# A decoder layer on one core: five float32r matmuls per k-tile where there were six, with the low part in a PSUM bank of its own

## The chip, the cores and the metric

The kernel runs on one core of one Trainium2 chip. The metric is the device time of one execution in microseconds (us), of which the median over repeated runs counts. In the profile the engines are PE (TensorE matmul), PEld (TensorE weight load), DVE (VectorE), ACT (ScalarE), POOL (GpSimd) and SP (SyncE, which here only issues DMA transfers). TensorE's clock has two levels, 1.2 and 2.4 GHz; the profile's PEclk is the share of 2.4 GHz that was granted.

## What is computed

One layer of a hybrid decoder over 512 prompt tokens and 8 sample tokens (520 columns in all), width 1024, feed-forward width 2816. Cut to what matters here:

```python
proj = rmsnorm(x) @ w_in                       # eight parts of 1024 columns; ga, gb are the last two
out_a = hgrn2(...) @ w_pa                      # first token mixer
out_b = (gelu(ly) * rglru(...)) @ w_pb         # second token mixer
merged = sigmoid(ga) * out_a + sigmoid(gb) * out_b
x = x + rmsnorm(merged @ w_o)
gate, up = split(rmsnorm(x) @ w_fi, 2)
x = x + rmsnorm((silu(gate) * up) @ w_fo)
```

## The kernel before

Everything is held transposed: 128 channels on the partitions, the 520 tokens (T) along the columns, `TH` = 260 being half of them. A **unit** is one output tile of 128 channels: weights of 128 input channels (a **k-tile**) by 128 outputs, times the activations' 520 columns, added up over 8 k-tiles (22 in the last projection, in four units of 6, 6, 5 and 5).

For float32 precision the product is made of three float32r products. Weights are split into a high part `wh` (a rounded copy, made by ACT, L358) and a low part `wl` (what is left, made by DVE, L720); activations are held in `acts` as a high slot xh and a low slot xl. `ktile` (L1217) issues six matmuls of 260 columns per k-tile: wh by xh, wh by xl and wl by xh, each for the two halves of the tokens. All six go into the two PSUM banks of `proj` 0 or 1 (units alternate), so that a bank holds the finished sum of its half. Each matmul loads its own weights.

The order of work on an engine is written out by hand, and engines meet at semaphores. `unit_done` counts units that PE has finished, `hi_ready` and `lo_ready` the weights' parts, `proj_free0/1` the times that a pair of PSUM banks was read out. The weights' parts have two buffers: `prep` on ACT and then on DVE makes them for unit u+2 after unit u has ended, while PE works on unit u+1. SP's queue brings weights into `raw`, four units deep.

The stages in order of time: HGRN2 (8 quads of units, with the mixer's own matmuls woven between k-tiles), RG-LRU (4 quads, with the gates' matmuls `gate_sums` into the PSUM tiles `pr` and `pi`), **merge** (`mix`: 8 quads; units 0 and 2 make the gates from xn, units 1 and 3 the branches), **output projection** (8 units), norm and **FFN in** (11 quads; the first two units are run together as `first_pair`, as the norm gives out its tiles), **FFN out** (8 outputs of four units), last norm.

In the merge, ACT takes the sigmoid straight out of PSUM (L606) and DVE multiplies it with the other unit's PSUM (L1075, L1082). In the output projection and FFN out, ACT squares and scales out of PSUM (L637/L638, L694/L695). In FFN in, DVE scales the gate out of PSUM (L1161) and multiplies the up part out of PSUM (L1170). The last steps of RG-LRU stand on the in-order engines among the first steps of the merge: ACT reads the last gates out of `pr` and `pi` (L529, L530), prepares weights, takes the first sigmoid (L606), and only then copies the last tile of the RG-LRU branch (L517), whose low part DVE makes (L986, semaphore `d_hl`).

The functions that the change touches, with those that call them:

Of the kernel before, what the change touches and what calls it, by code (L numbers as in the profile page):

```python
# [35 lines left out]

Q_HG, Q_LRU, Q_MIX, Q_OUT, Q_FFI, Q_FFO = NH, NH // 2, KT, 2, FT // 2, KT
# [5 lines left out]
G_FFO = G_FFI + Q_FFI  # L68

# [29 lines left out]
def hybrid_decoder(nc, x_prompt, x_sample, state_hgrn, state_lru, state_conv, norm_mix_pre, norm_mix_post,  # L99
# [3 lines left out]
    with ExitStack() as ctx:  # L103
# [39 lines left out]
        XN, OA, GB, MG, HN, HD = (0, 8), (16, 24), (32, 40), (48, 56), (0, 8), (16, 16 + FT)  # L143
# [204 lines left out]
        def _(eng):  # L348
# [253 lines left out]
            def branch_gate(j, part):  # L602

                eng.wait_ge(E("unit_done"), j * 4 + 4 * G_MIX + 2 * part + 1)
                eng.wait_ge(posted(1), j * 2 + 2 * G_MIX - 1 + part)
                act(halves(U(2 * part)), proj(0), AF.Sigmoid).then_inc(posted(0), 1)  # L606

            def mix(j):
                u0 = j * 4 + 4 * G_MIX

                if not isinstance(j, int):
                    prep(u0 + 2, 2)
                    branch_gate(j, 0)
                prep(u0 + 3, 3)
                prep(u0 + 4, 0)
                branch_gate(j, 1)
                prep(u0 + 5, 1)
                eng.wait_ge(E("d_mb"), j + 1)
                act(hi_of(MG, j), U(3), AF.Copy).then_inc(E("a_mhi"), 1)
# [12 lines left out]
            for i in range(Q_OUT):  # L632
                for s in range(4):
                    u = i * 4 + 4 * G_OUT + s
                    eng.wait_ge(E("unit_done"), u + 1)
                    eng.wait_ge(E("d_acc"), i * 4 + s - 1 if s else i * 4)
# [3 lines left out]
                    prep(u + 2, (s + 2) % 4)  # L640
            inverse_rms(0, 0)
# [18 lines left out]
            eng.wait_ge(E("d_gate0"), 1)  # L660
            act(U(1), U(0), AF.Sigmoid).then_inc(E("a_sgate"), 1)
            eng.wait_ge(E("d_hid0"), 1)
# [3 lines left out]
            def ffi(i):  # L666
                u0 = i * 4 + 4 * G_FFI
                for jj in (1,) if isinstance(i, int) else range(2):
                    j = i * 2 + jj
                    prep(u0 + 2 * jj + 2, (2 * jj + 2) % 4)  # L670
                    eng.wait_ge(E("d_slr"), j)
                    eng.wait_ge(posted(0), j + 2 * G_FFI + 1)
                    act(U(1), U(0), AF.Sigmoid).then_inc(E("a_sgate"), 1)  # L673
                    prep(u0 + 2 * jj + 3, (2 * jj + 3) % 4)
                    eng.wait_ge(posted(1), j + 2 * G_FFI + 1)
                    act(hi_of(HD, j), U(3), AF.Copy).then_inc(E("a_hhi"), 1)  # L676
# [5 lines left out]
            def ffo(i, last):  # L682
                for jj in range(2):
                    j = i * 2 + jj
                    for s in range(4):
                        u = i * 8 + 4 * G_FFO + 4 * jj + s
                        if not (last and jj == 1 and s >= 2):
                            eng.wait_ge(E("unit_done"), u + 1)
                            prep(u + 2, (s + 2) % 4, KSPLIT[(s + 2) % 4])
                    eng.wait_ge(E("unit_done"), u + 1)  # L690
                    if isinstance(i, int) and j == 0:
                        eng.wait_ge(E("d_hlo"), FT)
                    eng.wait_ge(E("d_acc"), j + (KT - 1))
                    act(halves(X(1 + jj)), proj(jj), AF.Square).then_inc(E("a_osq"), 1)  # L694
                    act(halves(U(j) if isinstance(i, int) else tmp[:, bass.ds(j * T, T)]), proj(jj), AF.Copy,  # L695
                        scale=PRM(j + R_FPOST)).then_inc(posted(jj), 1)
# [9 lines left out]
            act(extra[0:NB, 0:D].rearrange("p (a k) -> p a k", a=2), pr[0:NB, :, :], AF.Copy).then_inc(E("ys_ready"), 1)  # L706
# [3 lines left out]
        def _(eng):  # L710
# [358 lines left out]
            def mix(j):  # L1069
                u0 = j * 4 + 4 * G_MIX  # L1070
                if not isinstance(j, int):
                    prep(u0 + 2, 2)
                eng.wait_ge(posted(0), j * 2 + 2 * G_MIX + 1)
                eng.wait_ge(E("unit_done"), u0 + 2)
                tt(halves(U(1)), proj(1), halves(U(0)), MUL).then_inc(posted(1), 1)  # L1075
                prep(u0 + 3, 3)
                prep(u0 + 4, 0)
                eng.wait_ge(posted(0), j * 2 + 2 * G_MIX + 2)
                eng.wait_ge(E("unit_done"), u0 + 4)
                eng.wait_ge(E("d_mlo"), j)  # L1080
                eng.wait_ge(E("a_mhi"), j)
                tt(halves(U(3)), proj(1), halves(U(2)), MUL).then_inc(posted(1), 1)  # L1082
                prep(u0 + 5, 1)
                eng.wait_ge(posted(1), j * 2 + 2 * G_MIX + 2)
                tt(U(3), U(3), U(1), ADD).then_inc(E("d_mb"), 1)
# [4 lines left out]
            with eng.Fori(1, Q_MIX) as j:  # L1090
                mix(j)

            rows = tmp[:, 13 * T:13 * T + 4 * P]
            eng.wait_ge(E("p_rows"), 1)
            ch.link(cp(rows[0:72, 0:P], SA[0:72, 0:P]))
            ch.link(cp(rows[0:24, P:2 * P], SA[0:24, P:2 * P]))
            cp(rows[0:96, 2 * P:4 * P], SA[0:96, 2 * P:4 * P]).then_inc(E("rows_ready"), 1)


            for i in range(Q_OUT):  # L1100
                for s in range(4):
                    add_square(4 * i + s, s % 2, 2, 4 * i + s)
                    prep(i * 4 + 4 * G_OUT + s + 2, (s + 2) % 4)
            eng.wait_ge(E("n_rs"), 1)
            eng.wait_ge(E("xt_back"), 16)
            eng.wait_ge(posted(0), 2 * G_FFI)
            eng.wait_ge(posted(1), 2 * G_FFI)
# [36 lines left out]
            tt(U(0), U(0), X(0), MUL).then_inc(E("d_gate0"), 1)  # L1144
            eng.wait_ge(E("d_gate0"), 1)
# [4 lines left out]
            tt(U(3), U(3), U(2), MUL).then_inc(E("d_hid0"), 1)  # L1150
            eng.wait_ge(E("d_hid0"), 1)
# [3 lines left out]
            def ffi(i):  # L1155
                u0 = i * 4 + 4 * G_FFI
                for jj in (1,) if isinstance(i, int) else range(2):
                    j = i * 2 + jj
                    prep(u0 + 2 * jj + 2, (2 * jj + 2) % 4)
                    eng.wait_ge(E("unit_done"), u0 + 2 * jj + 1)  # L1160
                    tt(halves(U(0)), proj(0), halves(X(0)), MUL).then_inc(posted(0), 1)  # L1161
# [3 lines left out]
                    prep(u0 + 2 * jj + 3, (2 * jj + 3) % 4)  # L1165
                    eng.wait_ge(E("unit_done"), u0 + 2 * jj + 2)
                    eng.wait_ge(E("a_hhi"), j)
                    eng.wait_ge(E("d_hlo"), j)
                    eng.wait_ge(E("d_slr"), j + 1)
                    tt(halves(U(3)), proj(1), halves(U(2)), MUL).then_inc(posted(1), 1)  # L1170
                    eng.wait_ge(posted(1), j + 2 * G_FFI + 1)
                    eng.wait_ge(E("a_hhi"), j + 1)
                    tt(lo_of(HD, j), U(3), hi_of(HD, j).bitcast(F32), SUB).then_inc(E("d_hlo"), 1)  # L1173

            ffi(0)
            with eng.Fori(1, Q_FFI) as i:
                ch.begin(i - 1, 2)
# [3 lines left out]
            def ffo(i, last, first=False):  # L1181
                for jj in range(2):
                    if jj == 0 and not first:
                        add_square(i * 2 + (KT - 1), 2, 0, i * 2 - 1)
                    if jj == 1:
                        add_square(i * 2 + KT, 1, 0, i * 2)
                    for s in range(4):
                        if not (last and jj == 1 and s >= 2):
                            prep(i * 8 + 4 * G_FFO + 4 * jj + s + 2, (s + 2) % 4, KSPLIT[(s + 2) % 4])

            ffo(0, False, first=True)
            with eng.Fori(1, KT // 2 - 1) as i:
                ffo(i, False)
            ffo(KT // 2 - 1, True)
            add_square(2 * KT - 1, 2, 0, KT - 1)

# [17 lines left out]
        def _(eng):  # L1214
            mm = eng.matmul

            def ktile(s, par, reg, k, start, stop, koff=0):  # L1217

                xh, xl = acts[:, reg[0] + koff + k], acts[:, reg[1] + koff + k]
# [5 lines left out]
                return o  # L1225

# [207 lines left out]
            with eng.Fori(0, Q_MIX) as j:  # L1434
                for s, reg in enumerate((XN, OA, XN, GB)):
                    if s % 2:
                        eng.wait_ge(E("d_hl" if s == 3 else "d_olo"), NH)
                    unit(j * 4 + 4 * G_MIX + s, s, reg, free=j * 2 + 2 * G_MIX + s // 2)
# [3 lines left out]
            eng.transpose(SA[0:72, 0:P], hv, ident[:])  # L1442
            eng.transpose(SA[0:24, P:2 * P], cv[:, 0:24], ident[:])
            for k in range(2):
                o = eng.transpose(SA[0:96, (2 + k) * P:(3 + k) * P], cv[:, 24 + 96 * k:120 + 96 * k], ident[:])
            o.then_inc(E("p_rows"), 1)

            for i in range(Q_OUT):
                for s in range(4):
                    unit(i * 4 + 4 * G_OUT + s, s, MG, free=i * 2 + 2 * G_OUT + s // 2,  # L1450
                         ready=(lambda k: eng.wait_ge(E("d_mlo"), k + 1)) if i == s == 0 else None)
# [19 lines left out]
            for s in range(2, 4):  # L1471
                unit(4 * G_FFI + s, s, HN, free=2 * G_FFI + s // 2)
            with eng.Fori(1, Q_FFI) as i:
                for s in range(4):
                    unit(i * 4 + 4 * G_FFI + s, s, HN, free=i * 2 + 2 * G_FFI + s // 2)
# [87 lines left out]
```

## Time and profile before

| | |
|---|---|
| median of 3 runs | 1100.64 us (1100.53 to 1100.69) |
| span of the profiled execution | 1098.3 us |
| PE busy / PEld busy | 1055.9 us / 1034.8 us |
| DVE busy / ACT busy | 573.2 us / 434.1 us |
| mean granted clock | 0.992 |

The span runs from the first to the last instruction of the profiled execution. What lies around it, 2.3 us, is the difference to the runs' median; the profiled execution has no other time of its own. Matmuls overlap, and the profile models their ends, so that what a matmul costs is read from start to start of a row of them and not from its duration.

### The profile page before, as it was taken

The page shows a single profiled execution, that of the slowest core. Times are in us where ns is not written, and L with a number is a line of the kernel's source. Part 1 is how long each engine was busy: PE and PEld are TensorE (multiplying, and loading weights), DVE is VectorE, ACT ScalarE, POOL GpSimd, SP SyncE. Part 2 cuts the span into 40 slices and gives each one's busy share as a digit, 9 for nine tenths or more (in the row PEclk, how much of TensorE's full clock was granted, in tenths as well). Part 3 has the DMA queues.
Part 4 walks back from the last instruction along what each step waited for, and adds up shares of the span by engine and source line. Part 5 has one row for each costly group of instructions (what it writes and reads, how often), then busy time and mean ns, then how long its engine had stood idle before and what let it go on. Part 6 is the DMA issues. An engine that isn't in the chain of part 4 may idle for free.

```text
span 1098.3 us, 21670 instructions
## 1 busy us (share of the span) xinstructions
PE 1055.9 (96%) x8542; PEld 1034.8 (94%) x8542; DVE 573.2 (52%) x1028; ACT 434.1 (40%) x588; POOL 2.9 (0%) x9
## 2 busy tenths in 40 slices
PE   4899999999999999999999999699999999999997
PEld 3799999999999899999999999699999999999997
DVE  2666566657656788833333333855554554422223
ACT  5434335433442888822222233652323232322222
POOL 0000000000000000000000000000000000000000
PEclk9999999999999899999999999899999999999999
DMA  5533223222332233232333244033233323233321
GB/s 155 162 90 99 79 76 98 86 76 76 94 108 60 81 93 86 78 95 81 91 95 95 88 130 135 20 97 95 80 92 95 95 82 90 67 92 94 94 76 78
DMA packets 182881, 100.36 MB, mean 91 GB/s; under 512 B 3709, under 2 KB 181378, under 8 KB 182594
## 3 DMA queue, kind: packets, MB, share of 16 engines
q1 hardware_dynamic: 164898, 90.87, 27.8%
q10 hardware_dynamic: 17792, 8.91, 2.7%
q8 instruction: 21, 0.34, 0.1%
q0 software_dynamic: 160, 0.15, 0.0%
q14 instruction: 10, 0.08, 0.0%
HBM read 90.79 MB, written 9.13 MB: 91 GB/s over the span
## 4 chain that ended last, share of the span: by engine, by line
PE 90%; DVE 3%; ACT 2%; issue 1%; SPq 1%; DMA 1%; DVEq 0%; ACTq 0%
PE proj L1223 78%; PE pr L1322 5%; PE pi L1371 1%; DMA raw<-in_w_in 1%; PE pr L1376 1%; PE pi L1353 1%; PE pr L1345 1%; PE pi L1414 1%; PE pr L1414 1%; PE pi L1359 0%; ACT wh L358 0%; SPq L266 0%; DVE tmp L1122 0%; DVE acts L1110 0%; DVE raw L1202 0%
## 5 line engine op out<-in xcount | busy, mean ns | idle before, releaser
L1223 PE MATMUL proj<-acts,wh 128*128 128x260 f32 x4928 | 810.7, 287 | 15.5 <-DVE acts L1110 9.2
L1223 PEld LDWEIGHTS proj<-acts,wh 128*128 128x128 f32 x4928 | 679.9, 190 | 23.7 <-DVE acts L1110 10.8
L1223 PE MATMUL proj<-acts,wl 128*128 128x260 f32 x2464 | 498.5, 284 | 0.0
L1223 PEld LDWEIGHTS proj<-acts,wl 128*128 128x128 f32 x2464 | 381.9, 190 | 0.0
L720 DVE TENSOR_TENSOR wl<-raw,wh 128x1024 fp32r<-128x1024 f32 (+2 forms) x164 | 190.8, 1163 | 278.7 <-ACT wh L358 278.6
L358 ACT ACTIVATE wh<-raw 128x1024 fp32r<-128x1024 f32 (+2 forms) x164 | 165.6, 1010 | 358.9 <-PE proj L1223 350.5
L1322 PE MATMUL pr<-tmp 128*128 128x64 f32 (+1 forms) x512 | 66.4, 272 | 3.2 <-DVE tmp L947 3.2
L1322 PEld LDWEIGHTS pr<-tmp 128*128 128x128 f32 x512 | 62.9, 192 | 4.0 <-DVE tmp L947 3.4
L805 DVE TENSOR_TENSOR tmp<-tmp 128x256 f32<-128x256 f32 x56 | 23.6, 422 | 25.5 <-PE pr L1322 25.4
L676 ACT ACTIVATE acts<-tmp 128x520 f32 (+1 forms) x21 | 13.4, 639 | 42.4 <-DVE tmp L1170 42.4
L673 ACT ACTIVATE tmp<-tmp 128x520 f32<-128x520 f32 x21 | 13.5, 641 | 40.0 <-DVE tmp L1161 40.0
L817 DVE COPY_PREDICATED tmp<-masks,pr 128x256 f32<-128x256 uint8 x56 | 28.9, 516 | 0.0
L486 ACT ACTIVATE tmp<-pi 128x512 f32<-128x512 f32 x8 | 4.8, 597 | 56.2 <-PE pi L1371 56.2
L1173 DVE TENSOR_TENSOR acts<-tmp,acts 128x520 f32 (+1 forms) x21 | 14.7, 700 | 23.0 <-ACT acts L676 23.0
L729 DVE TENSOR_TENSOR extra<-extra 128x520 f32<-128x520 f32 x14 | 9.8, 697 | 27.2 <-ACT extra L637 21.0
L807 DVE TENSOR_TENSOR tmp<-tmp 128x256 f32<-128x256 f32 x56 | 23.4, 418 | 0.0
L1163 DVE TENSOR_TENSOR tmp<-tmp 128x520 f32<-128x520 f32 x21 | 14.7, 700 | 14.9 <-ACT tmp L673 14.9
L971 DVE SCALAR_TENSOR_TENSOR tmp<-tmp,prm 128x552 f32<-128x552 f32 x24 | 19.0, 794 | 4.3 <-ACT tmp L551 3.6
L1082 DVE TENSOR_TENSOR tmp<-proj,tmp 128x520 f32<-128x520 f32 x8 | 5.6, 699 | 27.6 <-PE proj L1223 27.6
L1075 DVE TENSOR_TENSOR tmp<-proj,tmp 128x520 f32<-128x520 f32 x8 | 5.6, 700 | 24.3 <-PE proj L1223 24.1
L1371 PEld LDWEIGHTS pi<-extra,tmp 128*128 128x128 f32 x128 | 15.0, 192 | 1.0 <-DVE tmp L855 1.0
L637 ACT ACTIVATE extra<-proj 128x520 f32<-128x520 f32 x8 | 4.8, 605 | 27.8 <-PE proj L1223 27.8
(239 smaller groups left out, 721.0 us busy)
## 6 DMA issues: line engine op xcount, KB each, us to landing
raw<-in_w_in SPq DMA_DIRECT2D x64, 512.0 KB, 4.0
raw<-in_w_ffn_in SPq DMA_DIRECT2D x44, 512.0 KB, 3.8
raw<-in_w_ffn_out SPq DMA_DIRECT2D x16, 384.0 KB, 3.1
raw<-in_w_ffn_out SPq DMA_DIRECT2D x16, 320.0 KB, 2.9
tmp<-in_state_hgrn ACTq DMA_DIRECT2D x8, 512.0 KB, 4.1
out<-tmp ACTq DMA_DIRECT2D x8, 512.0 KB, 3.2
raw<-in_w_branch_a SPq DMA_DIRECT2D x8, 512.0 KB, 3.6
raw<-in_w_branch_b SPq DMA_DIRECT2D x8, 512.0 KB, 3.5
```

Source lines behind the costliest of these rows:

```text
L358: act(wh[:, s % 2, 0:nk], raw[:, s, 0:nk], AF.Copy).then_inc(E("hi_ready"), 1)
L720: tt(wl[:, s % 2, 0:nk], raw[:, s, 0:nk], wh[:, s % 2, 0:nk].bitcast(F32), SUB).then_inc(E("lo_ready"), 1)
L805: ch.link(tt(q2, q2, tb[:, :, 0:1].to_broadcast([P, n, b]), MUL))
L807: tt(k1, k1, tb[:, :, 1:2].to_broadcast([P, n, b]), MUL).then_inc(E("d_L"), 1)
L817: eng.copy_predicated(cols_of(AT, hs)[:, :, 1, :], mask(i).rearrange(v, b=hs), bank[:, 0:TP // 2].rearrange(v, b=hs)).then_inc(E("d_take"), 1)
L971: ch.link(stt(XF, XP[:, j:j + NX - (CW - 1)], w(j), XF, MUL, ADD))
L1163: ch.then_wait(tt(U(2), U(0), U(1), MUL))
L1173: tt(lo_of(HD, j), U(3), hi_of(HD, j).bitcast(F32), SUB).then_inc(E("d_hlo"), 1)
L1223: o = mm(pp[par][:, hf, 0:TH], w, x[:, hf * TH:(hf + 1) * TH], start=start and n == 0, stop=stop and n == 2)
L1322: o = mm(bank[:, k * n:(k + 1) * n], KS[:, k * P:(k + 1) * P], rhs, start=True, stop=True)
L1371: o = mm(PM[:, b:b + 1], SS[:, b, :], QS[:, b:b + 1], start=True, stop=True)
L1414: o = mm(bank[:, hf, 0:TH], wblock(2 * bb + a), XC[:, hf * TH:(hf + 1) * TH], start=True, stop=True)
```

## The change

The high and low slots of an activation tile come to stand side by side in `acts`, so that a slice can run across the border. With `BETA` = 24, the work of a k-tile is five matmuls:

- wh by xh, first half: 260 columns, into bank 0;
- wh by xh, second half, and the first 24 columns of xl: 284 columns, into bank 1, the 24 standing behind the half;
- wh by the other 496 columns of xl: into a bank of their own (`pr`, half 0 or 1 by the unit's parity);
- wl by xh, two halves of 260 columns.

The columns are the same 1560 as before. A unit first runs the 496-column matmuls of all its k-tiles (`low_pass`, which needs only `wh`), and then the other four per k-tile (`high_pass`). In the first unit of the merge, of the output projection and of the later FFN-in units, the low pass comes late, before the last k-tile, behind a wait until `pr` has been read or the activations' low parts are there. Reading out takes more steps: ACT copies the 496 columns to SBUF (`low_part`), DVE copies the 24 and adds the two (`low_sum`), and what formerly read PSUM now reads this sum in SBUF. In the merge, the first sigmoid moves on ACT behind the last RG-LRU copy (L517) and the wait for `d_hl`. HGRN2, RG-LRU and `first_pair` keep their six matmuls.

```diff
+            def low_pass(s, par, reg, koff, nk, first, last, count):
+                for k in range(nk):
+                    o = mm(low_bank(par), wh[:, s % 2, k, :], both_of(reg, koff + k)[:, T + BETA:2 * T],
+                           start=first and k == 0, stop=last and k == nk - 1)
+                if count:
+                    o.then_inc(E("low_done"), 1)
+
+            def high_pass(s, par, reg, koff, ks, first, last, ready=None):
+                for k in ks:
+                    if ready:
+                        ready(k)
+                    x, a, b = both_of(reg, koff + k), wh[:, s % 2, k, :], wl[:, s % 2, k, :]
+                    start, stop = first and k == 0, last and k == ks[-1]
+                    mm(pp[par][:, 0, 0:TH], a, x[:, 0:TH], start=start, stop=False)
+                    mm(pp[par][:, 1, 0:TH + BETA], a, x[:, TH:T + BETA], start=start, stop=False)
+                    mm(pp[par][:, 0, 0:TH], b, x[:, 0:TH], start=False, stop=stop)
+                    o = mm(pp[par][:, 1, 0:TH], b, x[:, TH:T], start=False, stop=stop)
+                return o
...
+                if late is None:
+                    eng.wait_ge(E("hi_ready"), u + 1)
+                    low_pass(s, par, reg, koff, nk, first, last, last)
+                    eng.wait_ge(E("lo_ready"), u + 1)
+                    high_pass(s, par, reg, koff, range(nk), first, last, ready).then_inc(E("unit_done"), 1)
+                else:
+                    eng.wait_ge(E("lo_ready"), u + 1)
+                    high_pass(s, par, reg, koff, range(nk - 1), first, False, ready)
+                    late()
+                    low_pass(s, par, reg, koff, nk, first, last, last)
+                    high_pass(s, par, reg, koff, (nk - 1,), False, last).then_inc(E("unit_done"), 1)
...
+            def low_part(n, par, to):
+                eng.wait_ge(E("low_done"), n + 1)
+                act(to[:, BETA:T], low_bank(par), AF.Copy).then_inc(E("a_low"), 1)
...
+            def low_sum(n, u, par, low, to):
+                eng.wait_ge(E("unit_done"), u + 1)
+                ch.then_wait(cp(low[:, 0:BETA], low_rest(par)))
+                eng.wait_ge(E("a_low"), n + 1)
+                return tt(halves(to), proj(par), halves(low), ADD)
...
             eng.wait_ge(E("a_t"), NH)
             eng.wait_ge(E("a_a"), NH)
-            branch_gate(0, 0)
             branch_high(NH - 1)
             eng.wait_ge(E("d_hl"), NH)
+            eng.wait_ge(E("st_out"), 32 * NH)
             mix(0)
...
-                    unit(j * 4 + 4 * G_MIX + s, s, reg, free=j * 2 + 2 * G_MIX + s // 2)
+                    unit5(j * 4 + 4 * G_MIX + s, s, reg, free=j * 2 + 2 * G_MIX + s // 2,
+                          late=(lambda: eng.wait_ge(E("a_si"), NH)) if isinstance(j, int) and s == 0 else None)
...
-                    act(halves(X(s % 2)), proj(s % 2), AF.Square).then_inc(E("a_osq"), 1)
-                    act(halves(U(4 * i + s)), proj(s % 2), AF.Copy,
-                        scale=PRM(i * 4 + (R_MPOST + s))).then_inc(posted(s), 1)
                     prep(u + 2, (s + 2) % 4)
+                    eng.wait_ge(posted(s), 2 * G_OUT + n // 2 + 1)
+                    if n:
+                        eng.wait_ge(E("d_acc"), n)
+                    act(X(0), U(n), AF.Square).then_inc(E("a_osq"), 1)
+                    eng.wait_ge(E("a_osq"), n + 1)
+                    act(U(n), U(n), AF.Copy, scale=PRM(R_MPOST + n)).then_inc(E("a_osc"), 1)
```

## Rows read from the trace of the kernel before

**Rows 1.** The page's first part: busy time, share of the span, instructions.

```profile
PE 1055.9 (96%) x8542; PEld 1034.8 (94%) x8542; DVE 573.2 (52%) x1028; ACT 434.1 (40%) x588; POOL 2.9 (0%) x9
```

**Rows 2.** The chain in order of time, from FFN in on: start, us, what.

```profile
716.62 369.30 PE proj L1223 x3072
```

**Rows 3.** The page's costliest groups: the matmuls by wl, a third of L1223.

```profile
L1223 PE MATMUL proj<-acts,wl 128*128 128x260 f32 x2464 | 498.5, 284 | 0.0
```

**Rows 4.** Windows: stretch, us, busy us of each engine, granted clock, DMA.

```profile
716.62:1085.92 369.30, 369.30 (x3074) 369.23 (x3075) 156.81 (x191) 108.22 (x135) 0.00 (x0) 1.00 0.29 86
694.40:697.40 3.00, 3.00 (x14) 3.00 (x15) 2.97 (x6) 0.65 (x2) 0.00 (x0) 0.50 0.00 0
55.74:59.15 3.41, 3.41 (x18) 3.41 (x17) 1.33 (x2) 0.00 (x0) 0.00 (x0) 0.50 1.18 290
373.18:376.59 3.41, 3.41 (x12) 2.92 (x11) 3.34 (x8) 2.39 (x4) 0.00 (x0) 0.50 0.00 0
```

**Rows 5.** Timeline of PE in four places: start us, us, instructions, count.

```profile
85.32 0.50 PE L1365 MATMUL pr<-acts 24*128 24x512 f32 x1
85.75 0.75 PE L1223 MATMUL proj<-acts,wh 128*128 128x260 f32 x4
...
87.30 1.84 PE L1371 MATMUL pi<-extra,tmp 128*128 128x1 f32 x16
89.00 0.72 PE L1223 MATMUL proj<-acts,wh 128*128 128x260 f32 x4
...
440.59 1.04 PE L1414 MATMUL pr<-tmp 128*128 128x260 f32 x4
441.47 1.04 PE L1414 MATMUL pi<-tmp 128*128 128x260 f32 x4
...
695.85 1.07 PE L1223 MATMUL proj<-acts,wh 128*128 128x260 f32 x4
696.71 0.64 PE L1223 MATMUL proj<-acts,wl 128*128 128x260 f32 x2
```

**Rows 6.** Timeline of RG-LRU's end and the merge's first units: PE, ACT, DVE.

```profile
453.01 0.83 PE L1223 MATMUL proj<-acts,wh 128*128 128x260 f32 x4
...
457.95 0.69 ACT L530 ACTIVATE tmp<-pi,prm 128x520 f32<-128x520 f32 x1
...
459.95 1.05 ACT L358 ACTIVATE wh<-raw 128x1024 fp32r<-128x1024 f32 x1
...
464.95 0.72 PE L1223 MATMUL proj<-acts,wh 128*128 128x260 f32 x4
...
466.57 0.70 DVE L986 TENSOR_TENSOR acts<-tmp,acts 128x520 fp32r<-128x520 f32 x1 [0.62 <-ACT acts L517]
```

**Rows 7.** Groups of instructions by form: count, busy us, mean ns, idle before.

```profile
L720 DVE TENSOR_TENSOR wl<-raw,wh 128x1024 fp32r<-128x1024 f32 x84 | 102.9, 1225 | 146.0 <-ACT wh L358 145.9
L1163 DVE TENSOR_TENSOR tmp<-tmp 128x520 f32<-128x520 f32 x21 | 14.7, 700 | 14.9 <-ACT tmp L673 14.9
L973 DVE COPY cout<-tmp 128x24 f32 x6 | 1.1, 184 | 0.0
```

**Rows 8.** Timeline from the merge to the output projection: PE, DVE.

```profile
638.36 0.72 PE L1223 MATMUL proj<-acts,wh 128*128 128x260 f32 x4
...
642.24 0.70 DVE L1087 TENSOR_TENSOR acts<-tmp,acts 128x520 f32 x1 [1.04 <-ACT acts L619]
```

**Rows 9.** Timeline from the output projection's end to the norm: ACT.

```profile
684.76 0.60 ACT L637 ACTIVATE extra<-proj 128x520 f32<-128x520 f32 x1 [3.63 <-PE proj L1223]
...
688.20 0.69 ACT L366 ACTIVATE extra<-pr,eps 128x520 f32<-128x520 f32 x1
```

**Rows 10.** Timeline at the end of the last unit: ACT.

```profile
1085.93 0.60 ACT L694 ACTIVATE extra<-proj 128x520 f32<-128x520 f32 x1 [6.39 <-PE proj L1223]
```

**Rows 11.** Timeline of PE behind two waits: idle time before in brackets.

```profile
55.32 1.73 PE L1322 MATMUL pr<-tmp 128*128 128x128 f32 x8 [3.23 <-DVE tmp L947]
...
372.43 1.40 PE L1414 MATMUL pr<-tmp 128*128 128x260 f32 x4 [2.03 <-DVE tmp L975]
```

More of the change, by code:

```diff
@@ L1182, in ffo @@
                 for jj in range(2):
[L1183 to L1186, printed above, removed]
+                    j, u0 = i * 2 + jj, i * 8 + 4 * G_FFO + 4 * jj
+                    y = U(j) if isinstance(i, int) else tmp[:, bass.ds(j * T, T)]
+                    if not (first and jj == 0):
+                        add_square(j + (KT - 1), 1, 0, j - 1)
                     for s in range(4):
                         if not (last and jj == 1 and s >= 2):
-                            prep(i * 8 + 4 * G_FFO + 4 * jj + s + 2, (s + 2) % 4, KSPLIT[(s + 2) % 4])
+                            prep(u0 + s + 2, (s + 2) % 4, KSPLIT[(s + 2) % 4])
+                    low_sum(j + N_LOW, u0 + 3, jj, X(2), y).then_inc(posted(jj), 1)
             ffo(0, False, first=True)
             with eng.Fori(1, KT // 2 - 1) as i:
+                ch.begin(i - 1, 2)
                 ffo(i, False)
+                ch.end(KT // 2 - 2)
             ffo(KT // 2 - 1, True)
-            add_square(2 * KT - 1, 2, 0, KT - 1)
+            add_square(2 * KT - 1, 1, 0, KT - 1)
             eng.wait_ge(E("a_last"), 1)
@@ L1225, in ktile, with unit5 @@
                 return o
+            def low_pass(s, par, reg, koff, nk, first, last, count):
[15 more added lines that the diff above has]
+                return o
+            def unit5(u, s, reg, koff=0, nk=KT, par=None, free=None, first=True, last=True, ready=None, late=None):
+                par = s % 2 if par is None else par
+                if free is not None:
+                    eng.wait_ge(E(f"proj_free{par}"), free)
+                if late is None:
[9 more added lines that the diff above has]
+                    high_pass(s, par, reg, koff, (nk - 1,), False, last).then_inc(E("unit_done"), 1)
             def unit(u, s, reg, fill=None, koff=0, nk=KT, par=None, free=None, first=True, last=True, ready=None):
@@ L1449, in _ @@
                 for s in range(4):
-                    unit(i * 4 + 4 * G_OUT + s, s, MG, free=i * 2 + 2 * G_OUT + s // 2,
-                         ready=(lambda k: eng.wait_ge(E("d_mlo"), k + 1)) if i == s == 0 else None)
+                    first = i == s == 0
+                    unit5(i * 4 + 4 * G_OUT + s, s, MG, free=i * 2 + 2 * G_OUT + s // 2,
+                          ready=(lambda k: eng.wait_ge(E("d_mlo"), k + 1)) if first else None,
+                          late=(lambda: eng.wait_ge(E("d_mlo"), KT)) if first else None)
             eng.wait_ge(E("d_acc"), KT)
@@ L1481, in ffo @@
                             eng.wait_ge(E("d_hlo"), KOFF[s] + KSPLIT[s])
-                        unit(i * 8 + 4 * G_FFO + 4 * jj + s, s, HD, koff=KOFF[s], nk=KSPLIT[s], par=jj,
-                             free=i + 2 * G_FFO if s == 0 else None, first=s == 0, last=s == 3)
+                        unit5(i * 8 + 4 * G_FFO + 4 * jj + s, s, HD, koff=KOFF[s], nk=KSPLIT[s], par=jj,
+                              free=i + 2 * G_FFO if s == 0 else None, first=s == 0, last=s == 3)
             ffo(0)
```

173 lines of the change are left out of this document (110 added, 63 removed).

## The prediction

> **What bounds the kernel now.** The page's first part comes first: PE is busy in 96% of the span and PEld in 94%, DVE and ACT in about half of it [rows 1]. Busy PE is not yet a bound, so the chain in order of time is next: from FFN in to the end of FFN out it is one piece of 3072 matmuls of line L1223 in 369.30 us, with no other engine in it [rows 2]. That gives the price of one, 369.30/3072 = 0.1202 us from start to start, and of a k-tile, six of them, 0.7213 us; the merge and the output projection run at the same pace. The page's groups count 2464 matmuls by wl, two per k-tile, so 1232 k-tiles run through L1223 [rows 3]. Then the question is what the 0.1202 us consist of. In that stretch the granted clock is 1.00 of 2.4 GHz [rows 4], at which 260 columns stream in 260/2.4 = 108.3 ns. So 11.9 ns of each matmul are not columns. The change keeps the 1560 columns of a k-tile and drops one matmul with its weight load, so all its gain lies in those 11.9 ns, or in the rule behind them.
>
> Four places of the timeline bear on that rule [rows 5]. Sixteen float32 matmuls of one column (87.30 to 89.00 us) follow each other at 1.70/16 = 106 ns: with hardly a column to stream, a pair of weight load and matmul costs that much. Four float32 matmuls of 260 columns (440.59 to 441.47) follow at 220 ns, where two cycles per column make 216.7: a stream longer than the load hides the load, and some 2 to 3 ns are left. The same float32r matmul at the granted clock of 0.50 [rows 4] (695.85 to 696.71, four) costs 215 ns, where 260/1.2 = 216.7: again the stream alone. So the 11.9 ns appear where load and stream are about equally long. I read the 120 ns as the weight load's pace beside a float32r stream, and expect a longer stream to hide it.
>
> **The price of the new k-tile.** 260 columns, three times: 120.2 each, the loads being unchanged, 360.7 ns. 496 columns: 496/2.4 = 206.7 plus 2 = 208.7; its bounds are that, and 206.7 + 11.9 = 218.6 if the excess is paid by every matmul. The one wide float32r matmul in the trace, 24 rows by 512 columns, takes 0.43 us to the next start (85.32 to 85.75) [rows 5]; it starts together with its own load, and I take one load before it and one behind it out (2 x 106), which leaves 218 for 512 columns: near the lower bound, far from two cycles per column. 284 columns: 118.3 plus 2 = 120.4 from below, 118.3 + 11.9 = 130.2 from above; I take 123, since it lies nearest the 260-column row. Sum 360.7 + 208.7 + 123 = 692.4 ns, 28.9 less than 721.3; with both upper bounds 11.9 less, with both lower ones 31.5 less.
>
> Five-matmul k-tiles: merge 32 units of 8, output 8 of 8, FFN in 42 of 8, FFN out 8 of 22, in all 256 + 64 + 336 + 176 = 832. The first 16 of them lie in front of a new wait (below), so 816 count: 816 x 0.0289 = **23.6 us gained**.
>
> **What the added work hides behind.** Per unit, ACT copies 496 columns out of PSUM (0.60, as the 520 of L637 [rows 9]) and DVE copies 24 (0.184) and adds (0.700) [rows 7]. From FFN in to the end, DVE is busy 156.8 and ACT 108.2 of 369.3 us [rows 4]; 50 units add 44 and 30. In a unit of 5.5 us the longest string on DVE, in FFN in, is copy, sum and product for the finished unit and then `prep`, 0.18 + 0.70 + 0.70 + 1.23 = 2.8 us after `unit_done`, and the next use of that buffer comes 5.5 us after it, wl even 8 x 0.209 = 1.7 later, as the low pass needs only wh. So within the stages PE should not wait; were that wrong by 0.2 us per unit, 90 units would cost 18 us. The transfers are the same and go out at the same points of `lo_ready`.
>
> **What isn't hidden: four passages.** *RG-LRU to merge.* The first unit starts at 453.01 and its 28 early matmuls, 0.12 each, end at 456.6. Its low pass goes into `pr` and waits for the last gate read (L530), 457.95 + 0.69 = 458.64 [rows 6]: idle 2.0. With 8 x 0.209 + 0.48 the unit ends at 460.8. `prep` for unit 2 (L358, 459.95) starts 0.9 later, and everything behind it on ACT and DVE with it, so the last branch's low part (L986, 466.57 + 0.70) ends at 468.2 instead of 467.3. In the kernel before, the sigmoid of unit 0 had already freed the PSUM, and unit 2 started at 464.95. Now ACT does nothing for the merge before L986: low copy 0.60, then DVE's sum 0.70, then unit 2 at 469.6. So 4.7 us are lost, PE idle from 466.4 for 3.2. Behind that wait on ACT are `prep` for units 3 and 4 and the gates; their users come a unit later. *The clock.* Behind an idle time of 3.23, and again one of 2.03 us [rows 11], the clock went to 0.50 for 3.41 us [rows 4]. At 215 instead of 120 ns that loses 3.41 x 0.44 = 1.5. Both new idle times are of that size: 3.0 (bounds 0 and 3.4). *Merge to output projection.* The last low part ends at 642.24 + 0.70 = 642.94 [rows 8]. The new chain has 0.9 more in it (copy and sum), and `prep` moved behind the sum now runs beside ACT's high copy: about the same end. But PE arrives earlier: from 638.36, seven k-tiles of 4 x 0.12 end at 641.9; 0.9 lost. *Output projection to norm.* ACT squared the last unit out of PSUM at 684.76 and began the norm's logarithm (L366) at 688.20 [rows 9]. Now copy and sum come first (0.9), `prep` stands ahead of the square on ACT (to 685.9) and on DVE ahead of its addition (1.23, to 687.1); addition 0.7 and PE's sums, four at 220, put the logarithm at 689.1: 0.9 lost. *The end.* The last square, at 1085.93 [rows 10], waits for copy and sum: 1.0 lost. Together 4.7 + 3.0 + 0.9 + 0.9 + 1.0 = **10.5 us lost**.
>
> The profiled execution has a span of 1098.3 and, with 2.3 us around it, the median's 1100.64; the sum is made against that. 1100.6 - 23.6 + 10.5 = 1087.5. With the bounds of the passages (7.5 to 12.5) and of the 284 columns (22 to 31 ns per k-tile) this case reaches from 1082 to 1095. A measurement of this kernel can tell 0.2%, 2.2 us, from no change.
>
> **Rivals.** *The excess goes by the column.* If 120.2 ns are a reading rate of the float32r stream at the full clock, 0.462 ns per column, then 1560 columns cost the same in five matmuls as in six, the 10.5 us stay, and the time is 1111. For it: the half clock and float32, both slower per column, show no excess [rows 5]. Against it: the 512 columns at 218 ns by my count, where this rate asks 237. Its point of decision: with the other prices as taken, the kernel gets slower when the 496-column matmul costs more than 208.7 + 28.9 - 10.5/0.816 = 225 ns. Chance 0.11. The Trainium skill, "TensorE: Matmul & The Clock Gate", section "Back-to-back issue gap", gives an isolated matmul N/2.4 + 2.5 ns, so a dropped one would be worth only 2.5 ns, 2 us in all, and the time would be 1109; the trace disagrees for this shape, 120.2 where the rule has 110.8.
>
> *The excess is paid once per matmul.* 11.9 ns x 816 = 9.7 us gained, 10.5 lost: 1101, no change. For it: it is the plain reading of the steady stretch. Against it: the half clock and float32, where the same pair shows 3 ns at most. Chance 0.10.
>
> *The pace recovers behind the long matmuls.* If 120 ns is a pace of issue, the loads that pile up in the low pass let the 260-column matmuls run at 108.3 + 2.3: 59 ns per k-tile, 48 us, the time 1063. Against it: behind the wait at 716.62 the matmuls, long since issued, run at 120 on average for all that follows [rows 2]. Chance 0.04.
>
> *A stall within a stage that I have not seen*, as costed above, 1095 and up: 0.05. The forecast itself has 0.70.
>
> **How the numbers follow.** The likeliest case gives 1087.5. Its own range is 1082 to 1095. For eight in ten I go down to 1078, two fifths of the way to the recovery, and up to 1102, which takes in the matmul-by-matmul case; left out are the column case, the recovery and the worst of the stalls. Faster by over 0.2%: the forecast's 0.70, the recovery's 0.04, and 0.05 of the stall and the per-matmul case: 0.79. Within 0.2%: 0.08 of the per-matmul case. Slower: the column case and the rest, 0.13.
>
> **What would show it.** Start to start in the low pass: 209 ns right, 219 the second rival, 229 the first. The four of the high pass: 484 together, or 450 if the pace recovers. PE idle near 457 and 466 us, each followed by a granted clock of 0.50; a short wait ahead of the output projection's last k-tile; the norm's logarithm 4.3 us behind the output projection's end, before 3.4. No PE wait between two units of FFN in or out. The prediction is wrong if low copies on ACT come so late that `proj_free` holds PE in the steady stages, or if PE's new idle time draws the clock down for longer than one stretch of 3.41.

## The result and the profile after

The changed kernel takes 1105.99 us (median of four runs, 1104.66 to 1106.52) beside 1100.59 us (1098.96 to 1100.69) for the kernel before: the ratio is 1.0056, 95% interval 1.0041 to 1.0070. It is slower by 5.4 us, where 1087.5 and a gain had been forecast. The profiled execution has a span of 1104.0 us (1098.3 before) and a mean granted clock of 0.989 (0.992).

The page of the kernel after, its first part and five of its groups (line, engine, operation, count, then busy us, mean ns of one, idle time ahead):

```profile
PE 1053.0 (95%) x7710; PEld 1000.9 (91%) x7710; DVE 648.6 (59%) x1208; ACT 485.1 (44%) x678; POOL 2.9 (0%) x9
...
L1285 PE MATMUL proj<-acts,wh 128*128 128x284 f32 x832 | 244.1, 293 | 0.0
...
L1272 PE MATMUL pr<-acts,wh 128*128 128x496 f32 x832 | 206.9, 389 | 5.4 <-DVE tmp L746 2.9
...
L744 DVE COPY tmp<-proj 128x24 f32<-128x24 f32 x74 | 13.5, 182 | 152.2 <-PE proj L1287 151.9
...
L746 DVE TENSOR_TENSOR tmp<-proj,tmp 128x520 f32<-128x520 f32 x74 | 51.8, 700 | 10.5 <-ACT tmp L358 2.0
L358 ACT ACTIVATE tmp<-pr 128x496 f32<-128x496 f32 x74 | 42.4, 573 | 6.8 <-PE pr L1272 4.9
```

Against [rows 1], PE has lost 832 instructions as it should, but only 2.9 us of busy time, and PEld 33.9. The work added to DVE and ACT has the size that was forecast (0.182, 0.700, 0.573 us).

The chain in order of time (start, us, what) shows the low passes of units in the merge (two neighbours and, 28 units behind the first, a third) and of two in FFN in:

```profile
478.64 1.80 PE pr L1272 x8
484.36 1.79 PE pr L1272 x8
...
638.80 1.80 PE pr L1272 x8
...
799.17 1.80 PE pr L1272 x8
804.88 1.79 PE pr L1272 x8
```

Eight 496-column matmuls take 1.795 us: 224.4 ns from start to start, not 208.7. Units are (638.80 - 478.64)/28 = 5.72 us apart, so a k-tile costs 5.72/8 = 715.0 ns, where [rows 2] give 721.3. The median is 225 ns for the 496-column matmul and 130 for the 284-column one. A k-tile got cheaper by 6.3 ns, not by 28.9.

The timeline of the kernel after, at the four passages (start us, us, engine, line, in brackets the idle time and its releaser):

```profile
454.24 0.47 PE L1284 MATMUL proj<-acts,wh 128*128 128x260 f32 x1
...
459.16 0.69 ACT L527 ACTIVATE tmp<-pi,prm 128x520 f32<-128x520 f32 x1
...
459.90 2.85 PE L1272 MATMUL pr<-acts,wh 128*128 128x496 f32 x8 [1.87 <-ACT tmp L527]
...
463.73 1.06 ACT L350 ACTIVATE wh<-raw 128x1024 fp32r<-128x1024 f32 x1 [2.47 <-PE proj L1287]
...
470.45 0.70 DVE L1012 TENSOR_TENSOR acts<-tmp,acts 128x520 fp32r<-128x520 f32 x1 [0.70 <-ACT acts L514]
471.19 0.58 ACT L358 ACTIVATE tmp<-pr 128x496 f32<-128x496 f32 x1 [0.77 <-DVE acts L1012]
471.87 0.70 DVE L746 TENSOR_TENSOR tmp<-proj,tmp 128x520 f32<-128x520 f32 x1 [0.34 <-ACT tmp L358]
472.63 2.08 PE L1272 MATMUL pr<-acts,wh 128*128 128x496 f32 x8 [2.92 <-DVE tmp L746]
...
644.71 0.37 PE L1284 MATMUL proj<-acts,wh 128*128 128x260 f32 x1
...
649.03 2.06 PE L1272 MATMUL pr<-acts,wh 128*128 128x496 f32 x8 [0.65 <-DVE acts L1119]
...
691.65 0.18 DVE L744 COPY extra<-proj 128x24 f32<-128x24 f32 x1 [2.70 <-PE proj L1287]
691.87 0.70 DVE L746 TENSOR_TENSOR tmp<-proj,extra 128x520 f32<-128x520 f32 x1
...
694.71 1.14 PE L1328 MATMUL pr<-extra,ones 128*128 128x260 f32 x4 [3.10 <-DVE extra L755]
695.89 0.69 ACT L363 ACTIVATE extra<-pr,eps 128x520 f32<-128x520 f32 x1 [0.52 <-PE pr L1328]
...
724.55 0.39 PE L1284 MATMUL proj<-acts,wh 128*128 128x260 f32 x1 [1.15 <-DVE tmp L1173]
...
1090.64 0.18 DVE L744 COPY extra<-proj 128x24 f32<-128x24 f32 x1 [5.45 <-PE proj L1287]
```

These starts, set against the same ones of before [rows 2, 6, 8 to 10], divide the span without a rest:

| stretch | before, us | after, us | difference |
|---|---|---|---|
| start to the merge's first matmul (code that wasn't changed) | 453.01 | 454.24 | +1.23 |
| to the merge's third unit | 11.94 | 18.39 | +6.45 |
| to the output projection's first matmul | 173.41 | 172.08 | -1.33 |
| to its end, with the wait for `d_mlo` | 46.40 | 46.94 | +0.54 |
| to the norm's logarithm | 3.44 | 4.24 | +0.80 |
| to FFN in's third unit, the first with five matmuls | 28.42 | 28.66 | +0.24 |
| to the end of FFN out | 369.31 | 366.09 | -3.22 |
| to the end of the span | 12.37 | 13.36 | +0.99 |
| sum | 1098.3 | 1104.0 | +5.70 |

The losses are about as large as forecast. Most of the gain is missing: -3.22 us over the 512 k-tiles from FFN in's third unit to the end of FFN out, 6.3 ns for each.

Windows of the kernel after (us, busy of PE, PEld, DVE, ACT and POOL, granted clock, DMA) show where the clock was at its lower level:

```profile
54.80:61.40 6.60, 6.05 (x29) 6.05 (x29) 1.79 (x4) 0.00 (x0) 0.00 (x0) 0.50 0.89 221
460.95:464.25 3.30, 3.30 (x11) 2.81 (x10) 1.18 (x2) 0.83 (x2) 0.00 (x0) 0.50 0.00 0
...
472.00:560.00 88.00, 87.37 (x607) 82.75 (x608) 43.28 (x65) 34.09 (x46) 0.00 (x0) 1.00 0.30 90
```

Behind the new idle time of 1.87 us it fell for one stretch, with PE busy all through it; behind the one of 2.92 us it stayed at 1.00. The first window lies in HGRN2, which the change doesn't touch; there the stretch was 3.41 us before and is at least 6.60 in this execution. Ahead of it the two executions are level (the same matmul starts at 49.57 and 49.51), behind it this one is 1.3 us late (66.38 and 67.69), which is the table's first row. In the row of +0.24, behind the norm's logarithm, the clock is 0.50 from 696.50 to 706.50, where before it was 0.50 from 690.70 to 697.30.

### The profile page after: what moved, and what is told of

Same layout as the page of the kernel before. It is cut to its first block, busy times and chain, and to the rows that moved or that the text cites. A ratio compares the mean times of both kernels' runs of the same rounds, so it can differ in the third digit from the quotient of the medians.

```text
span 1104.0 us, 20558 instructions
## 1 busy us (share of the span) xinstructions
PE 1053.0 (95%) x7710; PEld 1000.9 (91%) x7710; DVE 648.6 (59%) x1208; ACT 485.1 (44%) x678; POOL 2.9 (0%) x9
## 4 chain that ended last, share of the span: by engine, by line
PE 89%; DVE 4%; ACT 2%; issue 1%; SPq 1%; DMA 1%; DVEq 0%; ACTq 0%
PE proj L1265 24%; PE pr L1272 17%; PE proj L1285 10%; PE proj L1286 9%; PE proj L1287 9%; PE proj L1284 9%; PE pr L1403 5%; PE pi L1452 1%; DMA raw<-in_w_in 1%; PE pr L1457 1%; ACT wh L350 1%; PE pi L1434 1%; PE pr L1426 1%; SPq L258 1%; PE pi L1440 0%
## 5 line engine op out<-in xcount | busy, mean ns | idle before, releaser
L1265 PE MATMUL proj<-acts,wh 128*128 128x260 f32 x1600 | 275.0, 295 | 14.1 <-DVE acts L1145 8.1
L1285 PE MATMUL proj<-acts,wh 128*128 128x284 f32 x832 | 244.1, 293 | 0.0
L1265 PEld LDWEIGHTS proj<-acts,wh 128*128 128x128 f32 x1600 | 222.6, 192 | 21.9 <-DVE acts L1145 9.5
L1284 PE MATMUL proj<-acts,wh 128*128 128x260 f32 x832 | 235.0, 283 | 1.1 <-DVE tmp L1173 1.1
L1286 PE MATMUL proj<-acts,wl 128*128 128x260 f32 x832 | 235.3, 283 | 0.0
L1287 PE MATMUL proj<-acts,wl 128*128 128x260 f32 x832 | 235.0, 282 | 0.0
L1272 PE MATMUL pr<-acts,wh 128*128 128x496 f32 x832 | 206.9, 389 | 5.4 <-DVE tmp L746 2.9
L1272 PEld LDWEIGHTS pr<-acts,wh 128*128 128x128 f32 x832 | 149.5, 189 | 28.0 <-DVE tmp L746 3.1
L1265 PE MATMUL proj<-acts,wl 128*128 128x260 f32 x800 | 162.5, 285 | 0.0
L1284 PEld LDWEIGHTS proj<-acts,wh 128*128 128x128 f32 x832 | 156.8, 188 | 5.9 <-DVE tmp L1173 1.4
L1285 PEld LDWEIGHTS proj<-acts,wh 128*128 128x128 f32 x832 | 156.6, 188 | 4.3
L1287 PEld LDWEIGHTS proj<-acts,wl 128*128 128x128 f32 x832 | 157.1, 189 | 0.0
L1286 PEld LDWEIGHTS proj<-acts,wl 128*128 128x128 f32 x832 | 156.6, 188 | 0.0
L1265 PEld LDWEIGHTS proj<-acts,wl 128*128 128x128 f32 x800 | 125.0, 191 | 0.0
L746 DVE TENSOR_TENSOR tmp<-proj,tmp 128x520 f32<-128x520 f32 x74 | 51.8, 700 | 10.5 <-ACT tmp L358 2.0
L358 ACT ACTIVATE tmp<-pr 128x496 f32<-128x496 f32 x74 | 42.4, 573 | 6.8 <-PE pr L1272 4.9
L831 DVE TENSOR_TENSOR tmp<-tmp 128x256 f32<-128x256 f32 x56 | 23.7, 423 | 26.7 <-PE pr L1403 26.4
```

Of the source, the lines that this page charges most:

```text
L358: act(to[:, BETA:T], low_bank(par), AF.Copy).then_inc(E("a_low"), 1)
L746: return tt(halves(to), proj(par), halves(low), ADD)
L831: ch.link(tt(q2, q2, tb[:, :, 0:1].to_broadcast([P, n, b]), MUL))
L1265: o = mm(pp[par][:, hf, 0:TH], w, x[:, hf * TH:(hf + 1) * TH], start=start and n == 0, stop=stop and n == 2)
L1272: o = mm(low_bank(par), wh[:, s % 2, k, :], both_of(reg, koff + k)[:, T + BETA:2 * T], start=first and k == 0, stop=last and k == nk - 1)
L1284: mm(pp[par][:, 0, 0:TH], a, x[:, 0:TH], start=start, stop=False)
```

## The experiments

Ratios are to the kernel before, on the same chip (1100.96 us, median of 15 runs, for the first four; 1100.71, of 11, for the last). Theory A: the float32r stream is slower than a column per cycle at the full clock, so that a long matmul saves next to nothing. Theory B: the stream is slowed by what runs beside it. Theory C: a fixed price per weight load is left.

**The matmul by itself.** Added behind the last output: rows of matmuls of one size on an idle core, then beside transfers, ACT copies and DVE additions.

```diff
+            def probe(n, count, kind="r"):
+                for k in range(count):
...
+                        o = mm(pp[0][:, 0, 0:n], wh[:, 0, k % 2, :], acts[:, HD[0] + k % 8, 0:n], start=True, stop=True)
...
+            for n in (192, 260, 284, 384, 496, 512):
+                probe(n, 24)
+            probe(512, 8, "f")
...
+            for n in (260, 496, 512):
+                probe(n, 24, "b")
```

> The kernel before, with extra matmuls on TensorE after its last output, while nothing else runs: float32r with 192 to 512 columns, 24 of each; float32 with 512; bfloat16 with 260, 496 and 512; then float32r with 260 and 496 columns beside DMA loads, beside ScalarE copies, beside VectorE additions. Theory A, the float32r stream itself is read slower than a column per cycle at the full clock (from the changed kernel's trace, 120.0, 130.7 and 224.6 ns for 260, 284 and 496 columns, that is 4.8 ns + 0.443 ns per column): quiet, 260 at 120, 384 at 175, 496 at 225, 512 at 232; bfloat16 260 at 111, 496 at 209; the same beside DMA, copies and additions. Theory B, the excess comes from what else reads and writes SBUF: quiet 260 at 111 and 496 at 209, and 120 and 225 only beside DMA or the other engines. Theory C, the weight load adds a fixed time to each matmul: 260 at 120 and 496 at 219. float32 with 512 columns should take 428 in each case, as a check of the clock.

The timeline of this kernel, on PE (start, us from the first start to the last end, line, shape, count). L1550 is float32r, L1547 float32, L1545 bfloat16:

```profile
1106.24 2.51 PE L1550 MATMUL proj<-acts,wh 128*128 128x192 f32 x21
1108.96 2.67 PE L1550 MATMUL proj<-acts,wh 128*128 128x260 f32 x21
1111.71 3.16 PE L1550 MATMUL proj<-acts,wh 128*128 128x284 f32 x23
...
1115.18 3.68 PE L1550 MATMUL proj<-acts,wh 128*128 128x384 f32 x20
1119.28 5.11 PE L1550 MATMUL proj<-acts,wh 128*128 128x496 f32 x22
1124.68 5.07 PE L1550 MATMUL proj<-acts,wh 128*128 128x512 f32 x21
1130.49 2.74 PE L1547 MATMUL proj<-acts,wh 128*128 128x512 f32 x6
1136.93 2.60 PE L1545 MATMUL proj<-tmp 128*128 128x260 bf16 x22
1139.80 4.97 PE L1545 MATMUL proj<-tmp 128*128 128x496 bf16 x23
```

From start to start it is (length less one matmul's duration)/(count - 1); for 496 float32r columns, with a median of 386 ns for one, (5.11 - 0.386)/21 = 0.225.

| columns | 192 | 260 | 284 | 384 | 496 | 512 |
|---|---|---|---|---|---|---|
| float32r, ns | 112 | 119.5 | 130.3 | 176 | 225 | 234 |
| bfloat16, ns | | 110.8 | | | 209.0 | 215.8 |
| float32, ns | | | | | | 430 |

The granted clock was 1.00 throughout these rows. Beside transfers, ACT or DVE, the 260 columns cost 119.2 and the 496 columns 224.7 to 224.9, with the DMA engines, ACT or DVE busy about nine tenths of the time or more (DMA beside the 260 columns: 0.80): B falls. The window of the 496 columns beside transfers (us, busy of PE, PEld, DVE, ACT and POOL, clock, DMA share, GB/s):

```profile
1155.51:1164.40 8.89, 8.89 (x42) 7.45 (x41) 0.00 (x0) 0.00 (x0) 0.00 (x0) 1.00 0.96 235
```

From 260 to 496 columns, a float32r column costs 105.5/236 = 0.447 ns and a bfloat16 column 98.2/236 = 0.416, which is one cycle of 2.4 GHz. The excess grows with the columns: C falls, A holds. The Trainium skill, "TensorE: Matmul & The Clock Gate", section "Back-to-back issue gap", gives N/2.4 + 2.5 ns for the gap of an isolated matmul of N columns; the bfloat16 rows agree (110.8 for 260 columns by both), the float32r rows don't (119.5).

**The low pass in two halves of 248 columns**, so that six matmuls run with all else as changed.

```diff
                 for k in range(nk):
-                    o = mm(low_bank(par), wh[:, s % 2, k, :], both_of(reg, koff + k)[:, T + BETA:2 * T],
-                           start=first and k == 0, stop=last and k == nk - 1)
+                    for c in range(2):
+                        w = (T - BETA) // 2
+                        o = mm(low_bank(par)[:, c * w:(c + 1) * w], wh[:, s % 2, k, :],
+                               both_of(reg, koff + k)[:, T + BETA + c * w:T + BETA + (c + 1) * w],
...
```

> The changed kernel with each 496-column matmul of the low pass made as two of 248: six matmuls per k-tile again, everything else as changed. Theory A (4.8 ns + 0.443 ns per column): two at 115 instead of one at 225, 5 ns per k-tile over 832 k-tiles, 4 us slower than the changed kernel, about 1110. Theory C (a fixed 11.9 ns per matmul): 12 ns per k-tile, 10 us, 1116. The prediction's theory (a weight load beside a float32r stream takes 120 ns): two at 120, 15 ns per k-tile, 13 us, 1119.

1108.32 us, ratio 1.0080 (1.0062 to 1.0098). Two low passes of its chain, 27 units apart:

```profile
482.40 1.82 PE pr L1274 x16
...
637.20 1.82 PE pr L1274 x16
```

1.82/16 = 114 ns for 248 columns, 228 for two, where the one of 496 costs 224.4. What counts is the whole k-tile: (637.20 - 482.40)/27 = 5.733 us per unit, 716.7 ns per k-tile beside 715.0. Taking the sixth matmul back costs 1.7 ns per k-tile, 1.4 us in all, less than A's 5 ns, and C's 12 are excluded. The medians differ by 2.3 us, and the intervals of the two ratios overlap. By the forecast's prices (120.2 twice instead of 208.7) it would have been 31.7 ns and 26 us.

This run also divides the 6.3 ns that the change gained per k-tile: the dropped matmul brings 1.7 of them. The other 4.6 (721.3 to 716.7) are there with six matmuls as well, once these are cut and ordered in the new way; what in the new cut or order brings them was not tried.

**The merge's first quad with six matmuls**, as before the change, with its order on ACT and DVE; the rest has five.

```diff
+            if FIRST:
+                branch_gate6(0, 0)
             branch_high(NH - 1)
             eng.wait_ge(E("d_hl"), NH)
+            if FIRST:
+                mix6(0)
             eng.wait_ge(E("st_out"), 32 * NH)
-            mix(0)
-            with eng.Fori(1, Q_MIX) as j:
+            mix(LO)
+            with eng.Fori(LO + 1, HI) as j:
...
```

> The changed kernel with the first quad of the merge done as before: six matmuls per k-tile, ScalarE's sigmoid ahead of the last RG-LRU copy; all else as changed. If the passage from RG-LRU to the merge costs what the trace shows (unit 2 starts 6.4 us later against the first unit than before, one stretch of half clock among it): 6.2 us faster than the changed kernel, about 1099.8. If the same chain holds TensorE a unit later anyway: within 1 us of the changed kernel, 1106.

1098.93 us, ratio 0.9985 (0.9976 to 0.9995): 7.1 us below the changed kernel, a little more than the entry's 6.45 less the 0.2 that 32 k-tiles then don't gain. The idle times at the entry and the low clock behind them are gone (clock 1.00 from 450 to 684 us).

**Five matmuls only inside the stages**: the merge's first and last quad, the output projection and the last output of FFN out keep six and read PSUM as before (192 + 336 + 154 = 682 k-tiles with five).

```diff
+FIRST, LAST, OUT6, END6 = 1, 1, 1, 1
+LO, HI = FIRST, Q_MIX - LAST
...
```

> Five matmuls only where nothing waits: merge quads 1 to 6, FFN in from its third unit on, FFN out but its last output (682 k-tiles); the first and last quad of the merge, the output projection and the last output as before. Accounting A (a k-tile saves 6.1 ns by the changed kernel's trace, and all else that was lost lies in the four passages): 1100.6 - 4.2 = 1096.4, faster than both. If the added read-out work costs TensorE time within the stages as well: 1100 or more. The prediction's price (28.9 ns): 1081.

1095.96 us, ratio 0.9962 (0.9948 to 0.9976): faster than both kernels, by 0.4% against the kernel before. In its timeline, the waits of PE ahead of the norm and of the last sums:

```profile
684.95 1.15 PE L1383 MATMUL pr<-extra,ones 128*128 128x260 f32 x4 [1.43 <-DVE extra L786]
...
1083.33 1.02 PE L1660 MATMUL proj<-ones,extra 128*128 128x1 f32 x8 [0.76 <-DVE extra L786]
```

The changed kernel waits 3.10 and 1.74 us there. With the passages gone, 682 x 6.3 ns = 4.3 us should be left of the change; the medians differ by 5.0.

**What in the stream is slow.** Theory R: reading the activations' bytes. Theory T: the way of this type through the array. Again rows behind the last output, each with one thing varied.

```diff
+                    elif kind == "b2":
+                        w, x = PW, PB[:, 0:2 * n].rearrange("p (n two) -> p n two", two=2)[:, :, 0]
+                    elif kind == "one":
+                        x = acts[:, HD[0] + k % 8, 0:1].to_broadcast([P, n])
+                    elif kind == "rows":
+                        w, x = w[0:32], x[0:32]
+                    elif kind == "cols":
+                        w, out = wh[:, 0, k % 2, 0:32], pp[0][0:32, 0, 0:n]
+                    elif kind == "odd":
+                        x = acts[:, HD[0] + k % 8, 1:n + 1]
...
```

> Appended to the kernel before: rows of 24 matmuls on an otherwise idle core, at start to start. Question: what in the float32r stream costs 0.45 ns per column where bfloat16 takes 0.417. Bytes read from the activation memory per column (theory R): one and the same float32r column repeated 496 times, or 32 rows of it instead of 128, drops to about 209 ns as for bfloat16, and bfloat16 columns two apart (248 of them) rise from 106 to 112. The type's way through the array (theory T): repeated column, 32 rows, 32 weight columns and a shifted start all stay within 1.5 ns of 224.7 and bfloat16 two apart stays within 1.5 ns of bfloat16 in a row. For 260 columns: 119.6 in all forms by T; by R about 112 for the repeated column and the 32 rows. If 32 weight columns alone shorten the 260-column matmul and not the 496-column one, the load is what holds the short one.

Its timeline, read as above: 496 columns, one column 496 times, 32 rows, all shifted by one column; then 248 bfloat16 columns side by side and two apart; then 260 columns, 260 on 32 rows, 260 with 32 weight columns, and one column 260 times:

```profile
1106.91 4.65 PE L1540 MATMUL proj<-acts,wh 128*128 128x496 f32 x20
1112.48 4.14 PE L1540 MATMUL proj<-acts,wh 128*128 128x496 f32 x19
1117.73 4.43 PE L1540 MATMUL proj<-acts,wh 32*128 32x496 f32 x19
...
1130.16 4.52 PE L1540 MATMUL proj<-acts,wh 128*128 128x496 f32 x19
...
1135.43 2.07 PE L1540 MATMUL proj<-tmp 128*128 128x248 bf16 x18
1138.09 2.03 PE L1540 MATMUL proj<-tmp 128*128 128x248 bf16 x17
...
1145.66 2.34 PE L1540 MATMUL proj<-acts,wh 128*128 128x260 f32 x18
1148.75 2.42 PE L1540 MATMUL proj<-acts,wh 32*128 32x260 f32 x19
1151.72 2.30 PE L1540 MATMUL proj<-acts,wh 128*32 128x260 f32 x18
1154.44 2.28 PE L1540 MATMUL proj<-acts,wh 128*128 128x260 f32 x19
```

With one matmul's 386, 372, 381 and 391 ns taken off, the first four are 224.4, 209.3, 224.9 and 229.4 ns; the bfloat16 rows (269 and 272 off) 105.9 and 109.9; the last four (284, 275, 282 and 275 off) 120.9 for 260 columns, 119.2 on 32 rows, 118.7 with 32 weight columns and 111.4 for one column. A column that is read again and again streams at bfloat16's rate, weights and type unchanged: T falls. R holds in its core, the reading, but not in its form: a quarter of the rows reads a quarter of the bytes and is no faster (224.9, and 119.2 where 112 was expected), and bfloat16 two apart loses 4.0 ns, half of the 8 by which 248 float32r columns exceed it (114 and 105.9). Nor is it the load that holds the 260 columns: with 32 weight columns one load is recorded with 108 ns instead of 188, and the matmul takes 118.7. (The row of 496 columns with 32 weight columns fell in part into a stretch at the lower clock and isn't read.) A repeated column also sends the same values again and again; that the values matter was not tried, but the shifted start and the spacing change the price with no value repeated. As far as these rows go, the limit belongs to how a partition steps from column to column; which part of it is spacing and which is bytes stays open.

**One column in the kernel itself**: the low pass of the changed kernel reads one column of the low part 496 times.

```diff
-                    o = mm(low_bank(par), wh[:, s % 2, k, :], both_of(reg, koff + k)[:, T + BETA:2 * T],
+                    x = both_of(reg, koff + k)[:, T + BETA:T + BETA + 1].to_broadcast([P, T - BETA])
+                    o = mm(low_bank(par), wh[:, s % 2, k, :], x,
                            start=first and k == 0, stop=last and k == nk - 1)
```

> The changed kernel, in which the 496-column matmul reads one column of the low part 496 times instead of 496 columns (so what it adds is not the low product; loads, matmuls, waits and copies stay). If the forecast's price of this matmul failed for the reading of its columns alone (theory R), it now costs the 209 ns that the forecast gave it: 15.5 ns less in each of 832 k-tiles, 12.9 us, so 1106.0 - 12.9 = 1093.1 on the scale of the runs shown, ratio to the kernel before 0.993, with the passages unchanged. If the stream in the kernel is slowed by something else than reading (theory T: its neighbours' loads, the busy memory around it), the matmul stays between 218 and 225 ns and the time between 1100 and 1106. The 284- and 260-column matmuls stay at 130.7 and 120 ns by both.

1095.76 us, ratio 0.9951 (0.9936 to 0.9966). Its chain:

```profile
486.43 1.67 PE pr L1273 x8
492.02 1.67 PE pr L1273 x8
```

1.67/8 = 209 ns: the price that the forecast had put into its sum, within 1 ns, once the columns needn't be read one by one. The 284-column matmul stays at 130 to 131 ns. The time fell by 10.2 us, 2.7 short of the 12.9 expected. Windows of this kernel show one more stretch at the lower clock, behind the merge's second new wait, that the changed kernel doesn't have, with PE busy in it:

```profile
460.80:464.00 3.20, 3.20 (x10) 2.67 (x10) 1.71 (x3) 0.84 (x2) 0.00 (x0) 0.50 0.00 0
474.50:477.70 3.20, 3.20 (x13) 2.90 (x13) 2.54 (x3) 1.94 (x3) 0.00 (x0) 0.50 0.00 0
```

By the forecast's price of such a stretch that is 1.5 us. The trace shows where the rest went. The profiled executions differ by 9.3 us (1104.0 and 1094.7). From FFN in's third unit to the end of FFN out this kernel is 7.8 us shorter, as it should be (512 x 15.5 ns = 7.9); from the merge's third unit to the output projection's end 3.1, where 304 k-tiles ask 4.7: the missing 1.6 fit that stretch. From there to FFN in's third unit it is 0.9 us longer, with the clock at 0.50 from 692.90 to 706.40 (696.50 to 706.50 in the changed kernel), and up to the merge's third unit 0.7 longer.

## Why the prediction was wrong

**The price of the new k-tile** is the step that failed. It put the 496-column matmul at 208.7 ns (bounds 208.7 to 218.6) and the 284-column one at 123 (120.4 to 130.2); they cost 224.5 and 130 to 131, the first beyond its upper bound, the second at it. The k-tile saves 6.3 ns instead of 28.9 and the whole change 5 us instead of 23.6. The cause, shown by the two runs with a repeated column: the 11.9 ns that the six-matmul kernel pays beyond 108.3 aren't the weight load's pace, which a longer stream hides, but mostly the float32r stream, which at the full clock doesn't read a new column each cycle (0.447 ns per column, a cycle being 0.417). A repeated column brings the 260-column matmul from 120.9 to 111.4 ns under the same loads.

Three inferences led there, all from [rows 5]. The half clock and the float32 matmul showed no excess, and that was taken as the load hidden behind a longer stream. But at both, a column takes 0.83 to 0.85 ns (215 and 220 ns for 260), nearly twice the 0.447 that reading asks: they are just as blind to a reading limit. And the 512 columns on 24 rows were put at 218 ns by taking two loads of 106 off the 0.43 us; in a row they cost 234, so that only 196 ns were start and end. A row from which almost half is subtracted by assumption was used to decide between 218 and 237.

**The rivals.** "The excess goes by the column" named the cause, with its chance of 0.11 and 1111 us; it held the 1560 columns to cost the same in the new form, where 6.3 ns per k-tile, 5 us, were gained (1.7 ns of them by the dropped matmul, as the run with two halves shows): hence 1106. Its point of decision, 225 ns for the 496-column matmul with the other prices as taken, was passed in effect: 224.5, with 130 instead of 123 for the other. "Once per matmul" falls: the excess over the columns is 11.2 ns at 260 and 18.3 at 496 (225 - 206.7), and a sixth matmul costs 1.7 ns, not 11.9. "The pace recovers" falls too: the four of the high pass keep their 120 and 130 ns.

**What the added work hides behind** was right. No PE wait lies between two units of FFN in or FFN out: from 724.55 to 1090.64 PE is busy all 366.09 us, at a clock of 1.00, with DVE busy 198.0 us and ACT 134.5.

**The four passages** were right within 1.3 us. The entry, 4.7 plus the clock's 3.0, came to 6.45, since only one of the two stretches at the lower clock came: 6.2 by the forecast's own prices. Merge to output projection: 0.9 forecast; the table's +0.54 and the 0.40 that its 64 k-tiles gain make 0.94. To the norm: 0.9 and 0.80. The end: 1.0 and 0.99. The run with six matmuls in the first quad confirms the entry in the runs' medians, and the run with five only inside the stages fits the others. Not foreseen: the 1.23 us ahead of the merge and the 0.24 us behind the norm's logarithm, in code that the change leaves as it was.

## What to carry to other kernels

Before a gain is built on an excess per instruction, find a row that varies the size alone at the same clock and type: a row at another clock or type that shows no excess may only be slower than the limit in question. When a term decides the sign, its bounds must hold the rivals' prices too; here the rival's 229 ns lay outside bounds of 208.7 to 218.6, and the sum never felt it. And a pipeline's passages (its first and last units) can cost more than a small gain inside it brings: keeping the old form there turned 5.4 us lost into 5.0 gained.

## What the runs showed of the hardware

A float32r matmul at the full clock costs 0.447 ns per column between 260 and 496 columns, bfloat16 0.416. Reading one column again and again removes the difference; fewer rows (32 for 128) or other engines at work don't, and a start shifted by one column adds 5 ns at 496. A matmul of 192 float32r columns took 112 ns, where 119.5 for 260 and that rate ask 89: there something other than the columns sets the pace. A load of 32 weight columns instead of 128 left 260 columns at 118.7.

An idle time of PE of 1.9 to 3.3 us isn't always followed by the lower clock. At the merge's entry, 1.87 us was (changed kernel) and 1.86 wasn't (two halves of 248, whose clock was 1.00 from 459.10 to 463.00 and from 470.70 to 476.00); 2.92 and 3.25 weren't, 3.40 was (one column repeated). In RG-LRU the same wait of 2.03 us was in the kernel before [rows 4, 11], and 2.07 wasn't in the changed one (1.00 from 374.00 to 378.00). What tells these apart was not tried.
